# The end of a two-block forward pass: a weight sum made by an adding transfer, and another order of the last row statistics and stores

## The diff under test

The fourth weight sum T4 = B21 - T2 leaves VectorE. ScalarE writes -T2 over the buffer of B21 (new stage `negative`, once B21's parts have been taken), and GpSimd issues two transfers that add B21 from device memory onto it. `v_sum` now comes before `c_sum` 4. Row blocks 0 and 1 are scaled wholly in `final` by VectorE, one pass per half, ahead of the last product's sums, and are stored as whole rows; row blocks 2 and 3 keep their early scaling by the gain and their scaling by ScalarE. The last tile of `prod` 6 is made in two halves of 256 columns, the second in another bank; its sum and, for row block 3, the square are cut likewise. A semaphore `x_rs` is merged into `prep_act`, with counts raised by one (left out below), which changes no order.

```diff
         gated_d, gated_m, merged, m_hi, m_lo = (sem(n) for n in ("gated_d", "gated_m", "merged", "m_hi", "m_lo"))
 
         form_sum, s_sum, s_hi, s_lo = (sem(n) for n in ("form_sum", "s_sum", "s_hi", "s_lo"))
-        prod_mm, snap, part_sum, c_sum = (sem(n) for n in ("prod_mm", "snap", "part_sum", "c_sum"))
+        prod_mm, snap, part_sum, c_sum, pool_in = (sem(n) for n in ("prod_mm", "snap", "part_sum", "c_sum", "pool_in"))
         ssf_ready, xo_g, f_var, f_rs, out_act, out_dve, out_done = (
             sem(n) for n in ("ssf_ready", "xo_g", "f_var", "f_rs", "out_act", "out_dve", "out_done"))
         raw_in = [sem(f"raw_in{i}") for i in range(2)]
...
             tile(("res", t))
             stage("res", t)
         both("prod", 2)
-        stage("t_sum", "T4")
+        stage("negative")
         stage("s_split", 1)
         split_form("T1")
         both("c_sum", 2)
...
         both("prod", 4)
         split_form("T4")
         both("u_sum")
+        both("v_sum")
         both("c_sum", 4)
-        both("v_sum")
         each("sq_early", 2, 3)
         both("prod", 5)
         both("c_sum", 5)
-        each("scaled", 0, 1, 2, 3)
+        each("scaled", 2, 3)
         both("prod", 6)
+        each("final", 0, 1)
         stage("c_sum", 6, 0)
-        each("final", 0, 1)
         stage("c_sum", 6, 1)
         each("final", 2, 3)
...
 
         form_raw = {"T3": raw[(B11 + 1) % 2], "B21": b21, "T2": raw[B11 % 2], "T1": t1, "T4": b21, "B22": b22}
         form_src = {chunk_of[n]: form_raw[n] for n in form_raw}
-        T_SUMS = ("T1", "T3", "T2", "T4")
+        T_SUMS = ("T1", "T3", "T2")
         S_SPLITS = (3, 2, 1, 4)
         kS = B11 % 2
         SH = {n: sb(f"S{n}H", [P, 4, 256], F32R, at) for n, at in ((3, 88), (2, M + 78), (1, M + 86), (4, 8 * (1 - kS)))}
...
         RES_OF = {2: (0, 0), 5: (1, 0), 6: (0, 256)}
         ROWS_OF = {2: (0, 0), 4: (2, 1), 5: (0, 1), 6: (2, 0)}
 
+        def column_cuts(n, t):
+            return [slice(0, 256), slice(256, 512)] if (n, t) == (6, 1) else [slice(0, 512)]
         def left_of(n):
 
             if n in S_OF:
...
             return [m[:, 4 * half:4 * half + 4, at:at + 256] for m in (mH, mL)]
 
         EARLY_ROWS, LAST_ROWS = (0, 1, 2, 3), (0, 1, 2, 3)
-        SCALED_ROWS = tuple(s[1] for s in order if s[0] == "scaled")
 
         def raw_of(c):
...
             quarter_in(b21, 1, 0, block_in[1])
             sp.wait_ge(tile_done, upto(("pm", KD - 1)))
             sp.dma_start(gfin[:], g_fin_d.partition_broadcast(P)).then_inc(con_in, 16)
-            for n, b in enumerate(LAST_ROWS):
-                for half, made in ((early_half[b], out_act), (1 - early_half[b], out_dve)):
+            rows = out_d.rearrange("(b p) d -> p b d", p=P)
+            for b in (0, 1):
+                sp.wait_ge(out_dve, 2 * b + 2)
+                sp.dma_start(rows[:, b, :], xo[:, b, :]).then_inc(out_done, 16)
+            for b in (2, 3):
+                for half, made, count in ((1, out_act, b - 1), (0, out_dve, b + 3)):
                     at = slice(512 * half, 512 * half + 512)
-                    sp.wait_ge(made, n + 1)
-                    sp.dma_start(out_d.rearrange("(b p) d -> p b d", p=P)[:, b, at], xo[:, b, at]).then_inc(out_done, 16)
-            sp.wait_ge(out_done, 32 * NB)
+                    sp.wait_ge(made, count)
+                    sp.dma_start(rows[:, b, at], xo[:, b, at]).then_inc(out_done, 16)
+            sp.wait_ge(out_done, 16 * 6)
 
 
         @block.tensor
...
                         pe.wait_ge(part_sum, 2 * t + 4)
                     to = bank[2 * (n % 3) + t]
                     opened = n in RES_OF
-                    if opened:
-                        half, b0 = RES_OF[n]
-                        for j in range(4):
-                            pe.matmul(to[:, P * j:P * j + P], xT[:, 4 * half + j, b0 + P * t:b0 + P * t + P], ident,
-                                      start=(j == 0), stop=False, is_transpose=True)
                     lh, ll = left_of(n)
                     wh, wl = weights(PROD[n])
-                    product(to[:], [((lh[:, k, at], ll[:, k, at]), (wh[:, k, :], wl[:, k, :])) for k in range(4)],
-                            first=not opened).then_inc(prod_mm, 1)
+                    for cut in column_cuts(n, t):
+                        if cut.start == 256:
+                            pe.wait_ge(c_sum, 3)
+                            to = bank[2]
+                        if opened:
+                            half, b0 = RES_OF[n]
+                            for j in range(cut.start // P, cut.stop // P):
+                                pe.matmul(to[:, P * j:P * j + P], xT[:, 4 * half + j, b0 + P * t:b0 + P * t + P], ident,
+                                          start=(P * j == cut.start), stop=False, is_transpose=True)
+                        product(to[:, cut], [((lh[:, k, at], ll[:, k, at]), (wh[:, k, cut], wl[:, k, cut])) for k in range(4)],
+                                first=not opened).then_inc(prod_mm, 1)
                 elif kind == "res":
                     b = 2 + s[1]
                     out = open_bank(s)
...
                         act.wait_ge(raw_in[c % 2], landed[c])
                     elif name in T_SUMS:
                         act.wait_ge(form_sum, T_SUMS.index(name) + 1)
+                    elif name == "T4":
+                        act.wait_ge(pool_in, 32)
                     else:
                         act.wait_ge(block_in[("B22", "B21").index(name)], 32)
                     if c >= B11 + FIRST:
...
                     A(mH[:, KD - 1, :], merged_at(KD - 1), ACT.Identity).then_inc(m_hi, 1)
                     loaded[0] = "natural_log_exp_and_others"
                     act.preload_act_table_set(loaded[0])
+                elif kind == "negative":
+                    act.wait_ge(form_sum, 3)
+                    wait_split(act, chunk_of["B21"])
+                    A(b21[:], form_raw["T2"][:], ACT.Identity, scale=-1.0).then_inc(snap, 1)
                 elif kind == "s_split":
                     n = s[1]
                     if n == 3:
...
                     act.wait_ge(c_sum, k + 1)
                     if k >= 2:
                         act.wait_ge(ssf_ready, k - 1)
-                    A(mt[k % 2][:], xo[:, b, 512 * half:512 * half + 512], ACT.Square,
-                      accum_out=ssf[:, 2 * b + half:2 * b + half + 1]).then_inc(ssf_ready, 1)
+                    if (kind, b) == ("final", 3):
+                        A(mt[k % 2][:, 0:256], xo[:, b, 0:256], ACT.Square, accum_out=ssf[:, 8:9]).then_inc(ssf_ready, 1)
+                        act.wait_ge(c_sum, k + 2)
+                        A(mt[k % 2][:, 256:512], xo[:, b, 256:512], ACT.Square,
+                          accum_out=ssf[:, 2 * b + half:2 * b + half + 1]).then_inc(ssf_ready, 1)
+                    else:
+                        A(mt[k % 2][:], xo[:, b, 512 * half:512 * half + 512], ACT.Square,
+                          accum_out=ssf[:, 2 * b + half:2 * b + half + 1]).then_inc(ssf_ready, 1)
                     if kind == "final":
                         first = 512 * early_half[b]
-                        act.wait_ge(f_var, EARLY_ROWS.index(b) + 1)
-                        act.wait_ge(ssf_ready, k + 1)
+                        act.wait_ge(f_var, EARLY_ROWS.index(b) + 1 + (b == 3))
+                        act.wait_ge(ssf_ready, k + 1 + (b == 3))
                         A(rsf[:, b:b + 1], ssf[:, 2 * b + half:2 * b + half + 1], ACT.Ln, bias=sst[:, b:b + 1], scale=1.0 / D).then_inc(act_step, 1)
                         act.wait_ge(act_step, step())
                         A(rsf[:, b:b + 1], rsf[:, b:b + 1], ACT.Exp, scale=-0.5).then_inc(f_rs, 1)
-                        act.wait_ge(f_rs, LAST_ROWS.index(b) + 1)
-                        act.wait_ge(xo_g, SCALED_ROWS.index(b) + 1)
-                        A(xo[:, b, first:first + 512], xo[:, b, first:first + 512], ACT.Identity, scale=rsf[:, b:b + 1]).then_inc(out_act, 1)
-
+                        if b >= 2:
+                            act.wait_ge(f_rs, b + 1)
+                            act.wait_ge(xo_g, b - 1)
+                            A(xo[:, b, first:first + 512], xo[:, b, first:first + 512], ACT.Identity, scale=rsf[:, b:b + 1]).then_inc(out_act, 1)
+        @block.gpsimd
+        def _(pool):
+            pool.wait_ge(snap, 3)
+            for k in (0, 2):
+                pool.dma_start(b21[:, 512 * k:512 * k + 1024].rearrange("p (k n) -> p k n", k=2), k_out2[:, 4 + k:6 + k, 0:512],
+                               accum_op=ALU.add).then_inc(pool_in, 16)
 
         @block.vector
         def _(dve):
...
                     elif name == "T3":
                         dve.wait_ge(block_in[0], 32)
                         TT(form_raw["T3"][:], b22[:], form_raw["T3"][:], ALU.subtract).then_inc(form_sum, 1)
-                    elif name == "T2":
+                    else:
                         dve.wait_ge(form_sum, 2)
```

(33 more changed lines are left out.)

## The computation

```python
    merged = (jax.nn.sigmoid(g_diff) * (o_diff @ w_proj_diff[layer])
              + jax.nn.sigmoid(g_mla) * (o_mla @ w_proj_mla[layer]))
    x = x + merged @ w_out[layer]        # 512 x 1024 by 1024 x 1024
return rms_norm(x, norm_final)           # each row: x * rsqrt(mean(x^2) + eps) * gain
```

## Where the time went without the edit

| | before |
|---|---|
| median of 3 runs | 1083.74 us (1083.55 to 1084.2) |
| profiled execution: time / span | 1083.35 us / 1081.6 us |
| granted TensorE clock, mean | 0.998 of full speed |
| PE busy | 1066.9 us (99%) |
| DVE (VectorE) busy | 747.4 us (69%) |
| ACT (ScalarE) busy | 430.8 us (40%) |
| POOL (GpSimd) busy | 0.2 us (0%) |
| chain that ended last | PE 86%, DVE 8%, ACT 3% of the span |

### One profiled run, no edit

The page is one execution under the profiler, slowest core; times in us unless marked ns, Lnnn a source line. Parts: engine busy times, 40 slices in busy tenths (PEclk is TensorE's granted clock), DMA queues, the critical chain, the costliest instruction groups (busy, mean ns, idle before and its releaser), DMA issues.

```text
span 1081.6 us, 13616 instructions
## 1 busy us (share of the span) xinstructions
PE 1066.9 (99%) x5373; PEld 856.3 (79%) x5373; DVE 747.4 (69%) x1182; ACT 430.8 (40%) x670; POOL 0.2 (0%) x4
## 2 busy tenths in 40 slices
PE   9999999999999999999999999999999999999997
PEld 6777877877878888888888887887776776888886
DVE  7998877868668887854488744655568536464498
ACT  7513655343442223222222234654357543232254
POOL 0000000000000000000000000000000000000000
PEclk9999999999999999999999999999999999999999
DMA  8422122121213323233422135333120322033212
GB/s 283 123 78 79 48 70 79 67 91 39 79 50 116 117 78 107 59 88 110 144 78 88 49 98 156 78 117 117 44 78 3 115 78 78 1 117 117 95 42 78
DMA packets 100239, 95.59 MB, mean 88 GB/s; under 512 B 5952, under 2 KB 91216, under 8 KB 100176
## 3 DMA queue, kind: packets, MB, share of 16 engines
q1 hardware_dynamic: 100000, 94.71, 27.8%
q10 hardware_dynamic: 176, 0.02, 0.0%
HBM read 92.60 MB, written 2.10 MB: 88 GB/s over the span
## 4 chain that ended last, share of the span: by engine, by line
PE 86%; DVE 8%; ACT 3%; issue 2%; DMA 1%; DVEq 0%; ACTq 0%
PE ring L1136 22%; PE ring L1138 22%; PE ring L1137 22%; DVE w_lo L2064 2%; PE bank L1136 2%; PE bank L1138 2%; PE bank L1137 2%; PE bank L1600 1%; PE bank L1395 1%; PE bank L1367 1%; PE bank L1300 1%; PE bank L1380 1%; PE bank L1624 1%; PE bank L1573 1%; PE ring L1463 1%
## 5 line engine op out<-in xcount | busy, mean ns | idle before, releaser
L1136 PE MATMUL ring<-act_hi,w_hi 128*128 128x512 f32 (+2 forms) x808 | 320.2, 396 | 0.9 <-DVE xT L2447 0.5
L1138 PE MATMUL ring<-act_hi,w_lo 128*128 128x512 f32 (+2 forms) x808 | 313.5, 388 | 0.0
L1137 PE MATMUL ring<-act_lo,w_hi 128*128 128x512 f32 (+2 forms) x808 | 313.2, 388 | 0.0
L1702 ACT ACTIVATE w_hi<-w_raw 128x2048 fp32r<-128x2048 f32 (+5 forms) x95 | 157.9, 1663 | 252.7 <-PE ring L1138 195.9
L2064 DVE TENSOR_TENSOR w_lo<-w_raw,w_hi 128x2048 fp32r<-128x2048 f32 (+4 forms) x100 | 188.0, 1882 | 4.0 <-ACT w_hi L1702 3.8
L1136 PEld LDWEIGHTS ring<-act_hi,w_hi 128*128 128x128 f32 x808 | 151.8, 188 | 37.1 <-issue 3.9
L1137 PEld LDWEIGHTS ring<-act_lo,w_hi 128*128 128x128 f32 x808 | 151.9, 188 | 31.4 <-issue 1.9
L1138 PEld LDWEIGHTS ring<-act_hi,w_lo 128*128 128x128 f32 x808 | 151.7, 188 | 31.4
L1136 PE MATMUL ring<-hidH,w_hi 128*128 128x512 f32 x176 | 68.5, 389 | 0.0
L1137 PE MATMUL ring<-hidL,w_hi 128*128 128x512 f32 x176 | 68.5, 389 | 0.0
L1138 PE MATMUL ring<-hidH,w_lo 128*128 128x512 f32 x176 | 68.5, 389 | 0.0
(11 more groups left out here) (417 smaller groups left out, 1659.1 us busy)
## 6 DMA issues: line engine op xcount, KB each, us to landing
w_raw<-in_w_in SPq DMA_DIRECT2D x30, 1024.0 KB, 5.3
w_raw<-in_w_up SPq DMA_DIRECT2D x22, 1024.0 KB, 5.1
w_raw<-in_w_out SPq DMA_DIRECT2D x6, 1024.0 KB, 5.3
w_raw<-in_w_down SPq DMA_DIRECT2D x8, 768.0 KB, 4.6
w_raw<-in_w_down SPq DMA_DIRECT2D x8, 640.0 KB, 4.3
w_raw<-in_w_in SPq DMA_DIRECT2D x7, 512.0 KB, 4.8
xin<-in_xt SPq DMA_DIRECT2D x8, 256.0 KB, 3.9
xT<-in_xt SPq DMA_DIRECT2D x2, 1024.0 KB, 6.5
```

The source lines that it names most:

```text
L1136: pe.matmul(out, ah, bh, start=(first and n == 0), stop=False)
L1137: pe.matmul(out, ah, bl, start=False, stop=False)
L1138: mm = pe.matmul(out, al, bh, start=False, stop=(last and n == len(pairs) - 1))
L1702: return act.activation(out, src, func, **more)
```

## On the chip

Run time stayed within half a per cent, up by 0.27%.

| | before | after |
|---|---|---|
| median | 1083.61 us (1083.55 to 1084.35, 7 runs) | 1086.94 us (1086.46 to 1087.74, 7 runs) |
| ratio | | 1.0027, 95% interval 1.0018 to 1.0037 |
| profiled execution: time / span | 1083.35 / 1081.6 us | 1086.59 / 1084.8 us |

The change costs 3.3 us, 0.3%. The page of the kernel after, busy time by engine: totals hardly move, VectorE does 1.4 us less, GpSimd 2.6 us more.

A forecast was written before the change was run, and what follows sets the result against it. The prediction took the tail on VectorE and ScalarE to set the end: third square 0.3 us later plus 0.3 for the cut square, sum +0.6 us, giving 1084.4 us, range 1082.9 to 1088.5.

The forecast's parts named there:

- the likeliest case, within 0.2%: Whole kernel: time within 0.2% of before, chance 0.58; slower by over 0.2% got 0.36, faster 0.06.
- danger: Adding transfers: past about 1057 each microsecond delays VectorE's whole tail by one; landing after 14 us makes 1089 us.
- the landing of the sum: GpSimd's transfers after ScalarE's negation: estimated 9 us against 8.5 us free, so 0.6 of the 2.2 us is lost.
- The end: VectorE, sums of L2750 to the last product's first result: 12.3 us instead of 9.9; ScalarE's third square 0.3 us later.
- waits of the row statistics: VectorE near the end: row statistics wait for squares of sums made later, +0.8 us.
- The cut square: Last row block's square made in two pieces: costs another 0.3 us.
- Half-width last products: Last product on TensorE: making it in half widths hardly moves TensorE's end.
- The strongest way to the other side: Quick adding transfer, ScalarE catching up without two scalings, cut last sum shortening the tail: 1.5 us less, 1082.2 us.

## Afterwards

### Why the prediction was right, and which term was off

The time lies in the forecast range, on its slower side; the likeliest case, within 0.2%, didn't come, and the change is 3.3 us (0.3%) slower where 0.6 us had been summed. The range reached that far because the prediction had named a late landing of the sum as its danger, and that is what came; but it didn't foresee the reason.

- **Main cause.** Taking the fourth sum from VectorE is worth 2.1 us, and a longer end takes just that back; what is left is that the sum arrives about 3 us late, because GpSimd held the second of its two adding transfers for 4.6 us. The parts were measured apart. With the fourth sum back on VectorE and the new end (order, passes, stores, cut last tile) kept, the kernel was 2.31 us slower than before; with the old end and the sum made by transfers it was 1.04 us slower, which is the late arrival less the work saved; together 3.35, and the whole change measured 3.33. With 1536 instead of 1024 bytes per partition for GpSimd's descriptors, so that the second transfer was issued at once, the changed kernel was only 0.21 us slower, and the interval of that difference includes zero.
- **The mis-sized term: the landing of the sum.** The prediction gave 9 us from the end of ScalarE's negation to the landing, estimated from a plain 1 MB transfer's 6.1 us, with 8.5 us free before VectorE would lose time. It took 11.8 us, and VectorE stood 2.86 us. The transfers themselves weren't the error: they landed 5.7 and 5.5 us after their issue, and when nothing held the second one both were there after 8.8 us, close to the estimate. The step that failed was to treat two issues as one transfer. GpSimd issued the second 4.6 us after it had done with the first, about 0.2 us after the first had landed; with more descriptor space, and nothing else changed but addresses, the two issues took 2.56 us back to back. So 1024 bytes per partition didn't hold the descriptors of both. Taking away that one hold gave back 3.1 us by the medians and 2.9 us by the traces, more than the 2.5 us between the 1084.4 us of the forecast and the 1086.94 us measured.
- **The end was right.** From the first sums of `u_sum` (the first additions of products behind the fourth weight sum) to the first sum of the last product the prediction took the 9.9 us of before, added 2.8 for four passes and 0.8 for waits of the row statistics, and took off 1.2 for two scalings: 12.3 us. It measured 12.25 (1064.46 to 1076.71). The cut square was put at 0.3 us; from the third square to the last pass took 3.55 us after and 3.34 before, 0.2 more.
- **Why the passes cost.** Before, ScalarE was the one that worked without a gap at the end, with a full pass per row block: its third square started 1.1 us after VectorE had begun the first sum of the last product, so VectorE's four scalings ahead of that sum hid behind it. The change took two passes from ScalarE, and it then waited 2.47 us for VectorE: the work had moved to the engine that was now last. Moving that one sum ahead of the four passes gained 1.4 us of time.
- **Half-width last products.** The last tile of the last product is made in two halves. The prediction said that these hardly move TensorE's end, and the end doesn't wait for it: TensorE opens the second half tile at 1073.26, while VectorE's first sum of that product starts only at 1076.71, behind the four passes. VectorE waited for TensorE's second half only once the transfers were quick, 0.31 us. No run took the cut alone away, so what it is worth by itself is not shown.
- **The strongest way to the other side**, a quick transfer and an end shorter by 1.5 us, didn't come even with the sum in time: with room for both transfers' descriptors the last pass was at 9.64 us from the opening of the last product, against 9.61 before.

Not run: the old end together with room for both transfers, which by these parts would show what the removed sum is worth where the end doesn't take it back; and what space one transfer's descriptors need.

### What to carry to other kernels

Work that is taken off a busy engine and handed to transfers is worth only what the next consumer's arrival allows: sum issue, hold and landing of every transfer in a row, and read the idle time between two issues on the issuing engine. Here a gap of 4.6 us that ended just after the earlier transfer's landing came from the descriptor space, and half as much space again gave back about 3 us. When passes move from one engine to another near the end, look at which engine the end then waits for, and try the sum that the other engine waits for ahead of the passes; here that gained 1.4 us.

### What the runs showed of the hardware

- An adding transfer of 512 KB from device memory onto 128 partitions took 1.22 to 1.33 us of GpSimd's time to issue and, with none other of its kind in flight, landed 5.5 to 5.9 us after the start of its issue (six transfers in three profiles). Two in flight at once landed 5.7 and 7.7 us after theirs, so they overlap: 8.8 us for both from the end of the negation, not 11.8. The Trainium skill (DMA: Bandwidth & Descriptors, Anatomy of one DMA — SWDGE (gpsimd) path) gives 2.0 us plus bytes over 436 GB/s for a transfer issued from GpSimd, by which 512 KB would take an estimated 3.2 us. For these adding transfers the measured 5.5 us and more decides.
- GpSimd held the second transfer's issue until 0.2 to 0.3 us after the first had landed, for 4.6 to 4.8 us in three profiles with 1024 bytes per partition of descriptor space, and not at all in one with 1536.
